# Offsets of the attention scores: split into two rounded parts, and turned by rounded products

## The chip, the cores and the metric

The kernel runs on one core of a Trainium2 chip. The metric is the device time of one execution in microseconds (us), lower is better. The engines of the core work side by side, each through its own list of instructions, and wait for each other by semaphores: TensorE (PE in the profile) multiplies matrices into PSUM, VectorE (DVE) and ScalarE (ACT) do the elementwise work, GpSimd (POOL) does a few elementwise operations on SBUF, and SyncE (SP) issues the DMAs.

## What is computed

One layer of a hybrid encoder on 256 tokens of width 1024, in float32: a mixer of three branches (differential attention, causal pooling, a Mamba-2 scan), cross-attention to 256 memory rows, and a mixture of 16 experts with two chosen per token. The part that the change touches is the attention of the first branch: 4 heads, each with two score maps, and one table of relative offsets that is added to both maps before the softmax.

```python
def diff_attention(q, k, v, lam, rel_table, subln_g, lam_init):
    ...
        bias = rel_table[rel_bucket(kpos[None, :] - qpos[:, None])]
        bias = jnp.transpose(bias, (2, 0, 1)).astype(jnp.float32)
        visible = (kpos[None, :] // CHUNK) <= (qpos[:, None] // CHUNK)
        s = jnp.einsum('bqhmd,bkhmd->bhmqk', qblk, k).astype(jnp.float32)
        s = s + bias[None, :, None]
        s = jnp.where(visible, s, -jnp.inf)
        p = jax.nn.softmax(s, axis=-1)
        attn = p[:, :, 0] - lam * p[:, :, 1]
```

## The kernel before

**The trunk.** The dense layers run as a stream of 80 weight chunks of 128 x 1024 values (`CHUNK`, in the order of `BLOCKS`). For each, SP loads the float32 weights into one of four buffers `raw`, ACT copies them to `wh` in the rounded type (`float32r`, L565), DVE subtracts to get the rest `wl` (L919), and PE makes three rounded products for each piece: high by high, rest by high, high by rest (L1410 to L1412). Splits run three chunks ahead of PE. Between chunks the engines do the work of the branches at places that the program writes out by hand: `SLOT` holds twelve places, one behind every second chunk of the gate blocks `g0` to `g5`, and all engines follow the same list.

**The attention.** In slots 0 to 3 PE makes the scores of heads 0 to 3 (`scores`), each into two PSUM banks, `pS1` and `pS0`, one per map. A bank has 384 columns in use: 256 for the second 128 queries (which see all 256 keys), 128 for the first 128 queries. L1515 puts q times k there, in unrounded float32. L1518 adds the offsets. They lie in SBUF as `toep` (128 x 4 x 256), one row per distance, which an anti-diagonal matrix of ones, `flip`, turns into place: four unrounded products per head, 256 columns and 128 columns for each map. The 128 columns are the columns 128 to 255 of the same `toep`. Then DVE takes the maxima (L981), ACT the exponentials (L611), DVE mixes the maps (L990 to L995), and PE transposes and multiplies by v in the following slots (L1526, L1534 to L1536).

**POOL.** POOL makes constants at the start (`flip` among them), computes reciprocal roots by a power (L509), and sets the unseen corner of `toep` to a large negative number (L522), on which PE waits once, in slot 0 (`toep_ready`). Its next operation after that is the squaring of the attention output (L528), behind head 3.

**Other names in the rows.** Between slot 0 and slot 1, PE makes the pooling products (L1583), ACT writes their rounded part (L704) and DVE their rest `al` (L1085); PE waits for that rest at the head of slot 1. While `toep` is made ready, DVE works through the softplus of the scan (L943 to L957, operations on 16 columns, each waiting for the one before), the normalization of the memory rows (L883) and the convolution (L935, L937). `big` holds the pooled rows and later the decay matrices of the scan (L1110 to L1133 on DVE, L535 on POOL, L1541 on PE). The experts follow from 290 us on (L1784, L1785, L1802), with weights in float32 that SP loads into 36 places, each as it comes free.

Of the kernel before, what the change touches and what calls it, by code (L numbers as in the profile page):

```python
# [6 lines left out]
F32 = mybir.dt.float32  # L7
F32R = mybir.dt.float32r
I32 = mybir.dt.int32
ALU = mybir.AluOpType  # L10
# [3 lines left out]
P = 128  # L14
S = 256
T = S // P
D = 1024
KD = D // P
EPS = 1e-6
HEADS = 4  # L20
QK = 64
VD = 128
SEEN = 64
# [14 lines left out]
LOW = -1e30  # L38
# [90 lines left out]
def program(nc, a, out):  # L129
    ctx = ExitStack()  # L130
    with ctx:
# [12 lines left out]
        def over_(base, name, shape, dt=F32, skip=0):  # L144

            return nc.alloc_sbuf_tensor_at(name, shape, dt, offset=home[base] + skip)
# [87 lines left out]
        px = big[:, 0:2048].rearrange("p (t h n) -> p t h n", t=T, h=XH)  # L234
        pxT = gflat[:, 0:2048].rearrange("p (m h n) -> p m h n", m=2, h=XH)
        wr = pr[:, 0:160].rearrange("p (k n) -> p k n", k=KD)
        sel = over_("toep", "sel", [P, 2, T, PER * CAP], F32R)
        sel_f32 = sel[:, :, :, :].bitcast(F32)
        row_half = (slice(0, CAP), slice(CAP, P))
# [29 lines left out]
        def s_(name):  # L269
            if name not in N:  # L270
                N[name] = sem(name)
            return N[name]
# [206 lines left out]
        def _(g):  # L479
# [39 lines left out]

            g.wait_ge(s_("rstd"), NORM["mem"] + T)  # L520
            g.wait_ge(s_("toep_in"), 16 * HEADS)
            g.memset(toep[64:P, :, S - SEEN:S], LOW).then_inc(s_("toep_ready"), 1)  # L522


            g.wait_ge(s_("o_copied"), 2 * HEADS)
# [881 lines left out]
        def _(pe):  # L1407
# [100 lines left out]
            def scores(h):  # L1508

                if h:  # L1510
                    pe.wait_ge(s_("score_exp"), 4 * h)
                blocks = [(t, w, lo, m, dst[:, 256 * (1 - t):256 * (1 - t) + w])
                          for t, w, lo in ((1, 256, 0), (0, 128, 128)) for m, dst in enumerate((pS1, pS0))]
                for t, w, _, m, d in blocks:
                    pe.matmul(d, qT[QK * m:QK * m + QK, h, P * t:P * t + P], kT[QK * m:QK * m + QK, h, 0:w],  # L1515
                              start=(t == 1), stop=False, skip_group_check=True)
                for t, w, lo, _, d in blocks:
                    mm = pe.matmul(d, flip[:, :], toep[:, h, lo:lo + w], start=False, stop=True, skip_group_check=True)  # L1518
                mm.then_inc(s_("scores_pe"), 1)

            def attn_T(h):
# [24 lines left out]
            for n in range(FIRST["xo0"]):  # L1546
# [38 lines left out]
                        if gi % 2:  # L1585
                            mm.then_inc(s_("pool_pe"), 1)
                if s == 0:
                    pe.wait_ge(s_("toep_ready"), 1)
                    for nm in ("q", "k"):
                        for half in range(2):  # L1590
                            pe.wait_ge(free[2 * (NAMES.index(nm) % 2) + half], NAMES.index(nm) // 2 + 1)
# [334 lines left out]
```

## Time and profile before

| | |
|---|---|
| runs | 519.15 us median of 3 (517.75, 519.15, 519.91) |
| profiled execution | 518.84 us, of which 517.0 us are the span of its instructions |
| PE busy | 495.0 us, 96% |
| DVE busy | 248.0 us, 48% |
| ACT busy | 196.1 us, 38% |
| POOL busy | 15.6 us, 3% |
| granted clock of PE | 0.99 of full speed on the mean |

The busy shares are means over parts with different limits, so they say little about a change in one part; the views below are cut to the part in question. PE's products are pipelined: the time of one in a row overlaps the next, and what a product costs is read from start to start. An idle time in brackets stands before the row's instruction, with what ended it. Each instruction in float32 that isn't rounded leaves two records.

### The profile page before, as it was taken

Reading aid. Unit: us, or ns where it says so; the run is one execution under the profiler, and the core shown is the slowest. Engines: PE = TensorE matmul, PEld = TensorE weight load, DVE = VectorE, ACT = ScalarE, POOL = GpSimd, SP = SyncE. Lnnn points to the kernel's source line nnn. Section 1 sums busy time; section 2 is a strip of 40 time slices with the busy share of each in tenths; the row PEclk is TensorE's granted clock in tenths of the full one; section 3 lists DMA queues with packets and bytes.
Section 4 is the critical chain, followed back from the end, with each engine's and each line's share of the span. In section 5 each row is a group of like instructions: output and inputs, shape, how many; then the busy total and the mean of one; then the engine's idle time right before and its main releaser. Section 6 shows DMA issues by size and latency. Waiting matters only on the chain.

```text
span 517.0 us, 7158 instructions
## 1 busy us (share of the span) xinstructions
PE 495.0 (96%) x2790; PEld 335.6 (65%) x2790; DVE 248.0 (48%) x469; ACT 196.1 (38%) x349; POOL 15.6 (3%) x30
## 2 busy tenths in 40 slices
PE   8999999989999999999999999999999999999882
PEld 7999998778888888898897534433443344333231
DVE  4764599876688689976565521111111111111113
ACT  6455657545626455355564212111211111111113
POOL 2000100000130000000100000000000000000000
PEclk9999999999999999999999999999999999999997
DMA  7887647443545548976959999999999999999972
GB/s 249 298 269 229 200 130 245 156 120 100 170 162 180 167 145 268 349 263 201 346 197 386 380 380 390 399 401 402 404 401 400 400 401 403 404 400 400 396 270 86
DMA packets 67002, 149.28 MB, mean 289 GB/s; under 512 B 8790, under 2 KB 14100, under 8 KB 66964
## 3 DMA queue, kind: packets, MB, share of 16 engines
q1 hardware_dynamic: 66948, 148.76, 79.8%
q8 instruction: 24, 0.39, 0.3%
q14 instruction: 14, 0.11, 0.1%
q10 hardware_dynamic: 16, 0.00, 0.0%
HBM read 147.69 MB, written 1.05 MB: 288 GB/s over the span
## 4 chain that ended last, share of the span: by engine, by line
issue 46%; PE 40%; DVE 9%; ACT 2%; DMA 1%; POOL 0%; POOLq 0%; ACTq 0%; DVEq 0%
PE bank L1410 11%; PE bank L1412 11%; PE bank L1411 11%; DVE wl L919 4%; PE bank L1433 1%; DVE xc L935 1%; PE bank L1518 1%; PE bank L1541 1%; DMA x<-in_x 1%; DVE al L905 1%; DVE big L965 1%; ACT wh L565 1%; PE bank L1515 0%; PE bank L1417 0%; DVE hm L883 0%
## 5 line engine op out<-in xcount | busy, mean ns | idle before, releaser
L919 DVE TENSOR_TENSOR wl<-raw,wh 128x1024 fp32r<-128x1024 f32 (+1 forms) x80 | 94.3, 1195 | 34.3 <-ACT wh L565 32.8
L565 ACT ACTIVATE wh<-raw 128x1024 fp32r<-128x1024 f32 (+1 forms) x80 | 82.1, 1042 | 65.7 <-PE bank L1412 50.2
L1410 PE MATMUL bank<-wh,ah 128*128 128x512 f32 (+2 forms) x248 | 95.2, 384 | 0.0
L1412 PE MATMUL bank<-wh,al 128*128 128x512 f32 (+2 forms) x248 | 93.3, 376 | 0.0
L1411 PE MATMUL bank<-wl,ah 128*128 128x512 f32 (+2 forms) x248 | 93.3, 376 | 0.0
L1412 PEld LDWEIGHTS bank<-wh,al 128*128 128x128 f32 x248 | 46.6, 188 | 8.6
L1410 PEld LDWEIGHTS bank<-wh,ah 128*128 128x128 f32 x248 | 46.7, 188 | 8.4 <-issue 0.3
L1411 PEld LDWEIGHTS bank<-wl,ah 128*128 128x128 f32 x248 | 46.7, 188 | 7.9
L1410 PE MATMUL bank<-ah,wh 128*128 128x256 f32 x160 | 45.8, 286 | 1.2 <-DVE wl L919 1.0
L1411 PE MATMUL bank<-al,wh 128*128 128x256 f32 x160 | 45.2, 283 | 0.0
L1412 PE MATMUL bank<-ah,wl 128*128 128x256 f32 x160 | 45.2, 283 | 0.0
L1342 DVE SCALAR_TENSOR_TENSOR y_lo<-bank,ant,y_hi 128x512 fp32r<-128x512 f32 x16 | 12.0, 750 | 69.0 <-ACT y_hi L817 69.0
L817 ACT ACTIVATE y_hi<-bank,ant 128x512 fp32r<-128x512 f32 x16 | 11.0, 687 | 72.0 <-PE bank L1802 67.7
L1410 PEld LDWEIGHTS bank<-ah,wh 128*128 128x128 f32 x160 | 30.6, 191 | 2.0 <-DVE wl L919 1.0
L1337 DVE TENSOR_TENSOR kT<-bank,kT 64x512 f32<-64x512 f32 x8 | 5.5, 689 | 53.4 <-ACT kT L812 53.4
L1411 PEld LDWEIGHTS bank<-al,wh 128*128 128x128 f32 x160 | 30.6, 192 | 0.1
L1412 PEld LDWEIGHTS bank<-ah,wl 128*128 128x128 f32 x160 | 30.6, 191 | 0.0
L1784 PE MATMUL bank<-wh_raw,expert_cols 128*64 128x512 f32 x60 | 27.6, 593 | 0.9 <-DMA wl_raw<-in_w_exp_up 0.9
L1784 PE MATMUL bank<-gates,expert_cols 128*64 128x512 f32 x60 | 27.4, 592 | 0.6 <-DMA gates<-in_w_exp_up 0.6
L1785 PE MATMUL bank<-wl_raw,expert_cols 128*64 128x512 f32 x60 | 27.6, 594 | 0.0
L1785 PE MATMUL bank<-gates,expert_cols 128*64 128x512 f32 x60 | 27.4, 593 | 0.0
L1337 DVE TENSOR_TENSOR normg<-bank,normg 64x512 f32<-64x512 f32 x8 | 5.5, 689 | 43.1 <-ACT normg L812 43.1
(338 smaller groups left out, 847.6 us busy)
## 6 DMA issues: line engine op xcount, KB each, us to landing
raw<-in_w_in SPq DMA_DIRECT2D x48, 512.0 KB, 4.6
gates<-in_w_exp_gate SPq DMA_DIRECT2D x15, 512.0 KB, 11.6
gates<-in_w_exp_up SPq DMA_DIRECT2D x15, 512.0 KB, 13.4
wh_raw<-in_w_exp_gate SPq DMA_DIRECT2D x15, 512.0 KB, 10.9
wl_raw<-in_w_exp_up SPq DMA_DIRECT2D x15, 512.0 KB, 12.0
raw<-in_w_branch SPq DMA_DIRECT2D x12, 512.0 KB, 4.6
ah_raw<-in_w_exp_gate SPq DMA_DIRECT2D x11, 512.0 KB, 10.6
al_raw<-in_w_exp_up SPq DMA_DIRECT2D x11, 512.0 KB, 12.6
```

The costliest lines, as they stand in the source:

```text
L565: act.activation(dst, src, ACT.Copy, scale=scale).then_inc(done, 1)
L817: act.activation(yh[:, :], src[:, :], ACT.Copy, scale=combs[:, p % 2:p % 2 + 1]).then_inc(s_("y_hi"), 1)
L905: dve.scalar_tensor_tensor(out=lo, in0=rest[kt // 2][:, 256 * (kt % 2):256 * (kt % 2) + 256], scalar=gain[:, kt:kt + 1], in1=hi.bitcast(F3 ...
L919: dve.tensor_tensor(wl[:, n % RING, 0:sz], raw[:, n % RING, 0:sz], wh[:, n % RING, 0:sz].bitcast(F32), ALU.subtract)\
L935: link(dve.scalar_tensor_tensor(out=xc[:, ct, :], in0=xr[:, ct, j:j + S], scalar=w(j), in1=xc[:, ct, :], op0=ALU.mult, op1=ALU.add))
L1337: dve.tensor_tensor(rows, src[r, :], rows, ALU.mult).then_inc(s_("act_rows"), 1)
L1342: dve.scalar_tensor_tensor(out=yl[:, :], in0=src[:, :], scalar=combs[:, p % 2:p % 2 + 1], in1=yh[:, :].bitcast(F32), op0=ALU.mult, op1=ALU ...
L1410: pe.matmul(dst, st[0], mv[0], start=start, stop=False, skip_group_check=True)
L1411: pe.matmul(dst, st[0], mv[1], start=False, stop=False, skip_group_check=True)
L1412: return pe.matmul(dst, st[1], mv[0], start=False, stop=stop, skip_group_check=True)
L1784: pe.matmul(dst[gate, :], st, gw[:, kk, :], start=(kt == 0), stop=(kt == KD - 1), skip_group_check=True)
L1785: mm = pe.matmul(dst[up, :], st, uw[:, kk, :], start=(kt == 0), stop=(kt == KD - 1), skip_group_check=True)
```

## The change

POOL first copies `flip` into a rounded `flip_r`, then splits the offsets: a copy to the rounded type (`bias_hi`) and the rest (`bias_lo`), in two pieces, 4 heads x 256 columns and 4 heads x 128 columns (the second piece is the columns 128 to 255 again, so that each head has its 384 columns in a row). All lie in parts of `gates` that nothing uses before the gate blocks are finished. The first use waits for three signals of POOL instead of one. PE then adds the offsets by two rounded products of 384 columns for each head and map, `bias_hi` and `bias_lo`, in place of two unrounded ones of 256 and 128.

```diff
+        bias_hi, bias_lo = (over_("gates", f"bias_{part}", [P, HEADS, 384], F32R, skip=4 * at)
+                            for part, at in (("hi", 3 * 512), ("lo", 3 * D + 2 * 512)))
+        flip_r = over_("gates", "flip_r", [P, P], F32R, skip=4 * (3 * 512 - P))
...
             g.wait_ge(s_("toep_in"), 16 * HEADS)
-            g.memset(toep[64:P, :, S - SEEN:S], LOW).then_inc(s_("toep_ready"), 1)
+            link(g.memset(toep[64:P, :, S - SEEN:S], LOW))
+            g.tensor_copy(flip_r[:, :], flip[:, :]).then_inc(s_("toep_ready"), 1)
+            for at, lo in ((0, 0), (256, P)):
+                dst, src = slice(at, at + S - lo), toep[:, :, lo:S]
+                link(g.tensor_copy(bias_hi[:, :, dst], src))
+                g.tensor_tensor(bias_lo[:, :, dst], src, bias_hi[:, :, dst].bitcast(F32), ALU.subtract)\
+                    .then_inc(s_("toep_ready"), 1)
...
-                for t, w, lo, _, d in blocks:
-                    mm = pe.matmul(d, flip[:, :], toep[:, h, lo:lo + w], start=False, stop=True, skip_group_check=True)
+                for dst in (pS1, pS0):
+                    for part in (bias_hi, bias_lo):
+                        mm = pe.matmul(dst[:, 0:384], flip_r[:, :], part[:, h, :], start=False, stop=part is bias_lo, skip_group_check=True)
                 mm.then_inc(s_("scores_pe"), 1)
...
-                    pe.wait_ge(s_("toep_ready"), 1)
+                    pe.wait_ge(s_("toep_ready"), 3)
```

PE, slot 0 (head 0), before: the score products, the offset products, and the first product of the next weight chunk.

```order
L1515 MATMUL bank<-kT,qT 128x256 [waits bank_free_2,bank_free_1,bank_free_3,bank_free_0,toep_ready]
L1515 MATMUL bank<-kT,qT 128x256
L1515 MATMUL bank<-kT,qT 128x128 x2
L1518 MATMUL bank<-toep,flip 128x256 x2
L1518 MATMUL bank<-toep,flip 128x128 x2
L1410 MATMUL bank<-wh,ah_52 128x512 [waits lo_done]
```

The same place after; the other three heads have the same form.

```order
L1524 MATMUL bank<-kT,qT 128x256 [waits bank_free_2,bank_free_1,bank_free_3,bank_free_0,toep_ready]
L1524 MATMUL bank<-kT,qT 128x256
L1524 MATMUL bank<-kT,qT 128x128 x2
L1528 MATMUL bank<-bias_hi,flip_r 128x384
L1528 MATMUL bank<-bias_lo,flip_r 128x384
L1528 MATMUL bank<-bias_hi,flip_r 128x384
L1528 MATMUL bank<-bias_lo,flip_r 128x384
L1419 MATMUL bank<-wh,ah_52 128x512 [waits lo_done]
```

Four products stay four, in another type and width; nothing else on PE changes its place. POOL, from the powers of the first two normalizations to the squaring of the attention output, before:

```order
L509 TENSOR_TENSOR small<-small 128x1 [waits mean_square] x4
L522 MEMSET toep 64x4x64 [waits toep_in,rstd]
L528 TENSOR_TENSOR xc<-o_rows 128x1024 [waits xst_ready,silu_done,o_copied]
```

And after:

```order
L512 TENSOR_TENSOR small<-small 128x1 [waits mean_square] x4
L525 MEMSET toep 64x4x64 [waits toep_in,rstd]
L526 CAST flip_r<-flip 128x128 [waits pool_step]
L529 CAST bias_hi<-toep 128x4x256
L530 TENSOR_TENSOR bias_lo<-toep,bias_hi 128x4x256 [waits pool_step]
L529 CAST bias_hi<-toep 128x4x128
L530 TENSOR_TENSOR bias_lo<-toep,bias_hi 128x4x128 [waits pool_step]
L537 TENSOR_TENSOR xc<-o_rows 128x1024 [waits xst_ready,silu_done,o_copied]
```

Five operations have come in between the memset and the squaring; `pool_step` is POOL's own count, by which it waits for its operation before.

## Rows read from the trace of the kernel before

**Rows 1.** Busy us by stretch: PE, weight loads, DVE, ACT, POOL; clock, DMA share, GB/s
```profile
62.00:93.00 31.00, 30.41 (x187) 26.95 (x185) 29.71 (x59) 21.27 (x28) 0.31 (x2) 1.00 0.62 188
93.00:105.00 12.00, 9.69 (x49) 7.84 (x48) 9.87 (x27) 5.07 (x14) 0.00 (x0) 1.00 0.39 126
105.00:257.00 152.00, 151.89 (x840) 130.94 (x840) 115.89 (x167) 78.33 (x133) 9.32 (x7) 1.00 0.63 206
...
470.00:500.00 30.00, 25.63 (x121) 9.29 (x118) 2.88 (x4) 4.09 (x8) 0.00 (x0) 1.00 1.03 391
```

**Rows 2.** PE in order of time: start us, us, what, idle before
```profile
67.24 0.39 PE L1410 MATMUL bank<-ah,wh 128*128 128x256 f32 x1 [0.20 <-DVE wl L919]
```

**Rows 3.** PE in order of time, heads 0 and 1
```profile
93.91 1.57 PE L1518 MATMUL bank<-toep,flip 128*128 128x256 f32 x8
95.24 0.48 PE L1410 MATMUL bank<-wh,ah 128*128 128x512 f32 x1
...
105.03 0.55 PE L1526 MATMUL bank<-ident,gain_b 128*128 128x128 f32 x3 [2.34 <-DVE al L1085]
...
106.37 1.57 PE L1518 MATMUL bank<-toep,flip 128*128 128x256 f32 x8
107.70 0.48 PE L1410 MATMUL bank<-wh,ah 128*128 128x512 f32 x1
```

**Rows 4.** PE in order of time, rounded products of 512 and 264 columns
```profile
45.99 0.39 PE L1412 MATMUL bank<-wh,al 128*128 128x512 f32 x1
46.22 0.28 PE L1410 MATMUL bank<-wh,ah 128*128 128x264 f32 x1
...
50.47 0.28 PE L1412 MATMUL bank<-wh,al 128*128 128x264 f32 x1
```

**Rows 5.** DVE, ACT and PE in order of time behind head 1
```profile
107.98 1.15 DVE L981 TENSOR_REDUCE small<-bank 128x1 f32<-128x256 f32 x4 [0.43 <-PE bank L1518]
...
116.79 1.15 DVE L981 TENSOR_REDUCE small<-bank 128x1 f32<-128x256 f32 x4 [1.46 <-PE bank L1518]
...
135.75 1.06 ACT L565 ACTIVATE wh<-raw 128x1024 fp32r<-128x1024 f32 x1 [0.94 <-PE bank L1412]
...
146.78 1.42 DVE L1110 TENSOR_TENSOR big<-bank,small 128x512 f32<-128x512 f32 x2 [0.58 <-PE bank L1541]
...
161.90 2.36 DVE L919 TENSOR_TENSOR wl<-raw,wh 128x1024 fp32r<-128x1024 f32 x2
...
163.42 0.39 PE L1410 MATMUL bank<-wh,ah 128*128 128x512 f32 x1
```

**Rows 6.** POOL in order of time
```profile
62.06 0.31 POOL L522 MEMSET toep<- 64x256 f32 x1
140.58 1.90 POOL L528 TENSOR_TENSOR xc<-o_rows 128x1024 f32<-128x1024 f32 x1 [78.21 <-ACT o_rows L623]
144.02 2.55 POOL L509 TENSOR_TENSOR small<-small 128x8 f32<-128x8 f32 x1 [1.54 <-DVE small L1104]
148.40 1.10 POOL L535 TENSOR_SCALAR_AFFINE_SELECT big<-big 128x1024 f32<-128x1024 f32 x1 [1.83 <-DVEq L1111]
...
255.20 1.61 POOL L509 TENSOR_TENSOR small<-small 128x2 f32<-128x2 f32 x1 [65.76 <-DVE small L899]
279.78 0.70 POOL L509 TENSOR_TENSOR small<-small 128x2 f32<-128x2 f32 x1 [22.97 <-DVE small L899]
```

**Rows 7.** DVE in order of time, beside three of POOL's operations
```profile
143.84 2.35 DVE L919 TENSOR_TENSOR wl<-raw,wh 128x1024 fp32r<-128x1024 f32 x2
...
148.34 1.42 DVE L1114 TENSOR_TENSOR big<-bank,small 128x512 f32<-128x512 f32 x2
...
255.03 2.35 DVE L919 TENSOR_TENSOR wl<-raw,wh 128x1024 fp32r<-128x1024 f32 x2
```

**Rows 8.** Stretches with a lower granted clock, columns as in rows 1
```profile
281.00:286.00 5.00, 5.00 (x11) 2.20 (x11) 4.00 (x23) 2.01 (x4) 0.00 (x0) 0.66 1.04 412
...
511.00:517.00 6.00, 0.00 (x0) 0.00 (x0) 0.88 (x2) 1.33 (x2) 0.00 (x0) 0.50 0.49 178
```

More of the change, by code:

```diff
@@ L1511, in scores @@
                     pe.wait_ge(s_("score_exp"), 4 * h)
-                blocks = [(t, w, lo, m, dst[:, 256 * (1 - t):256 * (1 - t) + w])
-                          for t, w, lo in ((1, 256, 0), (0, 128, 128)) for m, dst in enumerate((pS1, pS0))]
-                for t, w, _, m, d in blocks:
+                blocks = [(t, w, m, dst[:, 256 * (1 - t):256 * (1 - t) + w])
+                          for t, w in ((1, 256), (0, 128)) for m, dst in enumerate((pS1, pS0))]
+                for t, w, m, d in blocks:
                     pe.matmul(d, qT[QK * m:QK * m + QK, h, P * t:P * t + P], kT[QK * m:QK * m + QK, h, 0:w],
                               start=(t == 1), stop=False, skip_group_check=True)
-                for t, w, lo, _, d in blocks:
-                    mm = pe.matmul(d, flip[:, :], toep[:, h, lo:lo + w], start=False, stop=True, skip_group_check=True)
+                for dst in (pS1, pS0):
+                    for part in (bias_hi, bias_lo):
+                        mm = pe.matmul(dst[:, 0:384], flip_r[:, :], part[:, h, :], start=False, stop=part is bias_lo, skip_group_check=True)
                 mm.then_inc(s_("scores_pe"), 1)
```

## The prediction

> **What bounds the kernel now.** Read the stretches first [rows 1], then the edges of the stretch that the change touches. From 105 to 257 us TensorE (PE) is busy 151.89 of 152 us: there the time is PE's, and what is taken off PE comes off the end. From 62 to 93 us the figures of VectorE (DVE) matter: it is busy 29.71 of 31 us, and what is missing are the gaps between small operations that wait for each other. PE is nearly full there too (30.41), but it runs on DVE's heels: at 67.24 us it waits for a weight split by DVE [rows 2]. From 93 to 105 us both have holes, and the one that decides stands at 105.03 [rows 3]: PE has waited 2.34 us for DVE's rest part of the pooled columns (L1085). So up to 105 us the chain runs through DVE, after 105 through PE. At the far end, 470 to 500 us, the DMA engines are at share 1.03 (391 GB/s) and PE is busy 25.63 of 30 [rows 1]: the expert weights bound the end. Their loads are issued as buffers come free, and those come free by work behind 105 us; a shift of the trunk therefore moves the stream of weights, and the end, by the same amount. I take the shift through to the end one to one.
>
> **The products on PE.** Per head the four old offset products (L1518) hold PE from 93.91 to 95.24, again from 106.37 to 107.70, so 1.33 us [rows 3]. The new ones are four rounded products of 384 columns. Rounded products step 0.23 us at 512 columns (45.99 to 46.22) and 0.121 us at 264 (46.22 to 50.47 is 35 steps) [rows 4]; in between, 384 columns come to 0.121 + 0.109 x 120 / 248 = 0.17 us, so 0.69 us for four. Saved per head: 0.64 us. The change from unrounded to rounded work costs a little once per head, before as after, only at another place. Loading the weights hides as it does between all rounded products.
>
> **Where the saving counts.** Head 0 lies at 93.9, ahead of the wait that DVE ends at 105.03. DVE comes to the maxima of head 0 only behind its own work, so PE just waits 2.98 instead of 2.34 us: worth 0. Heads 1, 2 and 3 lie where PE bounds: 3 x 0.64 = 1.92 us. Does something else become late? DVE waits for the offsets of head 1 for 0.43 us and of head 2 for 1.46 [rows 5], so behind head 2 its own chain is 1.28 us earlier; head 3 finds it still 0.64 behind PE's gain. ScalarE (ACT) takes that up at 135.75, where it waits 0.94 us for PE; from there the splits follow PE by the full 1.92. The tightest place later is PE's chunk at 163.42 against the pair of splits that starts at 161.90, whose first is done near 163.1: 0.3 us apart. But that chain of DVE begins at 146.78, waiting 0.58 us for PE's products (L1541), so it moves along. I keep 1.92.
>
> **The five new operations on POOL.** They follow the memset of `toep` at 62.06 [rows 6], in order: a copy of 128 columns, a copy of 1024, a subtraction of 1024, a copy of 512, a subtraction of 512. The scores need them at 93 us; queued behind them on POOL is only the squaring at 140.58. As a wait they cost nothing, with over 20 us to spare. Their length by rows: a subtraction of 1024 has two inputs like L528, 1.90 us; a copy of 1024 has one like L535, 1.10 us; the halves some 1.0 and 0.6; the small copy 0.3, by the memset. Together 4.9 us, from 62.4 to about 67.4.
>
> What they do to DVE is the term that decides. The trace shows that the two exclude each other. POOL's power of two columns takes 0.70 us at 279.78 and 1.61 us at 255.20, where DVE has begun a split (L919, both inputs in SBUF) at 255.03 [rows 6, 7]: POOL stood for 0.91 us, until that split was over. The power of eight columns at 144.02 took 2.55 us and looks the same. In the other direction no row decides. None has POOL stream 1024 columns while DVE wants two inputs from SBUF: L528 ran while DVE waited, and at 148.40 (L535) DVE's second operand came from PSUM. So the cost to DVE is bounded from both sides: 0 (the second split behind 144.02 ran beside the power; the pair took its usual 2.35 us) and 4.9 us, POOL's whole time. Less than 0 is excluded, since nothing is taken from DVE. I take a value near the top: two or eight columns are read in a moment, but 1024 columns are read through the whole operation, and it is the same door at which POOL stood for 0.91 us. DVE is full from 62 on, first with pairs of tiny operations (softplus), every second with two SBUF inputs, then with splits: it meets POOL's operation within 0.2 us and gets one short operation in between two of POOL's. Five times some 0.15 us run free: 4.9 - 0.7 = 4.2 us that DVE is later. PE sits on DVE's heels at 67.24, so it cannot cover this, and up to 105 us DVE has no idle time of its own to take it up: +4.2 us.
>
> On this door the Trainium skill ("SBUF — State Buffer", Who interferes with whom) says that a VectorE instruction with two SBUF inputs and a GpSimd instruction that reads SBUF lock each other out, for the whole instruction of whichever came first. The half that POOL waits agrees with the 1.61 us row. "For the whole instruction" does not agree with the second split at 144.02, which by it would have started over 1 us late. By the rule at its word the sum has +4.2 to +4.9 here; by the 144.02 row alone it has 0.
>
> **The sum.** +4.2 - 1.92 = +2.3 us. On the profiled execution (span 517.0, time 518.84) that is 521.1; the runs shown have a median of 519.15, 0.3 more, and with it I forecast **521.4 us**.
>
> **The rivals.**
> - *POOL and DVE do not hinder each other (0.20).* Then only the products count: -1.92, 517.2 us. For it: the 2.35 us pair beside the power, and DVE undisturbed beside L535 (1.42 us for two, as at 146.78). Against it: the 0.91 us that POOL stood.
> - *They hinder each other in part (0.10)*, where POOL gives the door back between pieces: DVE loses 0.5 to 3.4 us, 517.7 to 520.6.
> - *POOL's rounded outputs are slow (0.12).* No row has POOL write the rounded type. If rounding makes its copies and subtractions half as long again, DVE loses 5 to 7 us, and the kernel ends at 522.3 to 524.3, slower. This passes 0.5% from a DVE loss of 4.5 us. ACT and DVE write the rounded type without loss, which speaks against it.
> - *The clock (0.06).* Without a DVE loss PE's wait before 105.03 grows to 2.98 us. After PE's last product the granted clock is down to 0.50 (1.2 GHz) from 511 us on, and in the thin stretch from 281 to 286 it is 0.66 on the mean [rows 8]. It was 1.00 through the 2.34 us wait [rows 1]. A mean of 0.66 over 5 us is 3.4 us at 0.50, so PE would lose 1.7: 518.9. In my forecast the long wait lies at 67 us instead; a fall there costs the same 1.7 us, but PE has 2.98 us of waiting before 105 to pay it from.
> - *The products do not get faster (0.02)*: at the old pace 1536 columns take 2.66 us, +1.33 for each of three heads, 4 us slower than now without any loss on DVE, 523.2.
>
> **How the numbers follow.** The forecast's case has 0.50, with a DVE loss of 3.4 to 4.9, 520.6 to 522.2. Half a per cent is 2.6 us, about what a measurement of this kernel can tell from none: 516.6 to 521.7. Of the 0.50 some 0.35 lie within it and 0.15 above; slow outputs and products that gain nothing add 0.13 above. No blocking, partial and the clock lie within it, but for 0.03 below. Faster 0.03, within 0.69, slower 0.28. The range goes from 516.9 (no blocking, with run to run spread) to 523.5 (most of the slow outputs).
>
> **What the profile after would show.** The two subtractions on POOL, DVE's operations between 62 and 68 us with single ones of 1 to 2 us instead of 0.2, or as many idle holes; softplus ending near 70 instead of 66; PE's wait at 67.24 grown from 0.20 to over 4; the wait for L1085 ending near 109.2 with about 3 us; offset groups of 0.69 us, and from there to the end one and the same shift of +2.3. If softplus still ends at 66, the first rival holds, and the wait ends at 105.0. My forecast is wrong if DVE's loss is small, if POOL's operations are not about 1.1 and 1.9 us, or if the shift does not reach the end.

## The result, and the profile after

The changed kernel takes 521.71 us (median of 12 runs, 519.05 to 522.83); the kernel before, run beside it, 518.75 us (12 runs, 517.61 to 519.97). The ratio is 1.0046, 95% interval 1.0031 to 1.0060: slower by 2.4 us (1.6 to 3.1). A second set on another occasion (after_again, below) gave 1.0047. The forecast was +2.3 us and 521.4. (The two medians alone lie 3.0 us apart. Here and below a difference that stands beside a ratio is worked out from the ratio.)

The profiled execution of after took 519.05 us (span 517.3). It is the shortest of its 12, only 0.3 above the span of before; what that means comes further down. The places are read first.

POOL in order of time, the five new operations (before: [rows 6]); columns are start us, us, engine, line, operation, out<-in:

```profile
62.40 0.33 POOL L526 CAST flip_r<-flip 128x128 fp32r<-128x128 f32 x1
62.68 1.04 POOL L529 CAST bias_hi<-toep 128x1024 fp32r<-128x1024 f32 x1
63.80 2.43 POOL L530 TENSOR_TENSOR bias_lo<-toep,bias_hi 128x1024 fp32r<-128x1024 f32 x1
66.16 0.62 POOL L529 CAST bias_hi<-toep 128x512 fp32r<-128x512 f32 x1
66.86 1.31 POOL L530 TENSOR_TENSOR bias_lo<-toep,bias_hi 128x512 fp32r<-128x512 f32 x1
```

DVE in order of time at the same place, operations of 16 columns of softplus, and the split that follows:

```profile
62.82 0.92 DVE L958 TENSOR_TENSOR small<-small 128x16 f32<-128x16 f32 x1
63.78 0.18 DVE L959 TENSOR_SCALAR small<-small 128x16 f32<-128x16 f32 x1
63.99 2.27 DVE L958 TENSOR_TENSOR small<-small 128x16 f32<-128x16 f32 x1
66.30 0.52 DVE L959 TENSOR_SCALAR small<-small 128x16 f32<-128x16 f32 x1
66.85 0.18 DVE L958 TENSOR_TENSOR small<-small 128x16 f32<-128x16 f32 x1
67.06 1.14 DVE L959 TENSOR_SCALAR small<-small 128x16 f32<-128x16 f32 x1
...
70.09 1.22 DVE L928 TENSOR_TENSOR wl<-raw,wh 128x1024 fp32r<-128x1024 f32 x1
```

An operation of this form takes 0.18 us where nothing holds it. Four took 0.92, 2.27, 0.52 and 1.14. Each begins while one of POOL's four large operations is under way and ends with it (63.74 and 63.72; 66.26 and 66.23; 66.82 and 66.78; 68.20 and 68.17). Taken off at 0.18 each, they are 0.74 + 2.09 + 0.34 + 0.96 = 4.13 us. Between two held operations DVE does one free one or none, and the small copy of 128 columns at 62.40 held nothing. The split behind softplus starts at 70.09; the same split of the kernel before starts at

```profile
65.97 1.22 DVE L919 TENSOR_TENSOR wl<-raw,wh 128x1024 fp32r<-128x1024 f32 x1
```

so DVE lost 4.12 us, and the four held operations account for it.

PE in order of time, with the idle time before an operation and what ended it, at the places of [rows 2] and [rows 3]:

```profile
71.36 0.58 PE L1419 MATMUL bank<-ah,wh 128*128 128x256 f32 x1 [4.35 <-DVE wl L928]
...
109.14 0.55 PE L1536 MATMUL bank<-ident,gain_b 128*128 128x128 f32 x3 [2.25 <-DVE al L1094]
...
110.47 0.44 PE L1528 MATMUL bank<-bias_hi,flip_r 128*128 128x384 f32 x1
110.75 0.34 PE L1528 MATMUL bank<-bias_lo,flip_r 128*128 128x384 f32 x1
...
111.27 0.39 PE L1419 MATMUL bank<-wh,ah 128*128 128x512 f32 x1
...
133.87 0.49 PE L1536 MATMUL bank<-ident,gain_b 128*128 128x128 f32 x3
```

The 0.20 us wait of [rows 2] has become 4.35. The wait that DVE ends at 105.03 in [rows 3] ends at 109.14, +4.11. The offset group of a head is 110.47 to 111.27, 0.80 us instead of 1.33; its first step is 0.28, the three others 0.17 or 0.18. The product at 133.87 is that of 131.53 in the kernel before:

```profile
131.53 0.49 PE L1526 MATMUL bank<-ident,gain_b 128*128 128x128 f32 x3
```

From the wait to there PE needs 24.73 us instead of 26.50, 1.77 less for three heads. The shift is +4.11 - 1.77 = +2.34 at 133.87.

### The profile page after: what moved, and what is told of

The parts are those of the page before. It is cut to its first block, busy times and chain, and to the rows that moved or that the text cites. A ratio compares the mean times of both kernels' runs of the same rounds, so it can differ in the third digit from the quotient of the medians.

```text
span 517.3 us, 7131 instructions
## 1 busy us (share of the span) xinstructions
PE 492.3 (95%) x2774; PEld 334.5 (65%) x2774; DVE 252.1 (49%) x469; ACT 196.2 (38%) x349; POOL 21.2 (4%) x35
## 4 chain that ended last, share of the span: by engine, by line
issue 46%; PE 41%; DVE 10%; ACT 2%; POOL 0%; POOLq 0%; ACTq 0%; DVEq 0%
PE bank L1419 11%; PE bank L1421 11%; PE bank L1420 11%; DVE wl L928 3%; PE bank L1426 2%; PE bank L1442 1%; DVE xc L944 1%; DVE small L958 1%; PE bank L1551 1%; DVE al L914 1%; DVE big L974 1%; ACT wh L574 1%; PE bank L1528 1%; DVE small L959 1%; PE bank L1524 0%
```

## Where the shift of the profiled execution goes

Behind the trunk the shift of +2.34 holds up to the gather for the router (269.64 against 267.32 in before, +2.32), is +1.79 at the first expert product, and +0.94 at the end. PE and DVE in order of time, after:

```profile
292.27 0.64 PE L1794 MATMUL bank<-zs,expert_cols 128*64 128x512 f32 x1
...
511.95 0.88 DVE L1412 TENSOR_SCALAR scaled<-hm,small 128x512 f32<-128x512 f32 x2 [0.22 <-POOL small L512]
```

and the same two operations before:

```profile
290.48 0.64 PE L1784 MATMUL bank<-zs,expert_cols 128*64 128x512 f32 x1
...
511.01 0.88 DVE L1403 TENSOR_SCALAR scaled<-hm,small 128x512 f32<-128x512 f32 x2 [0.22 <-POOL small L509]
```

The four DMA issues of the output then took 3.00 us in before's execution and 2.36 in after's, which leaves +0.3 of the span. Between 269 and 292 the execution of before had a stretch at the lower clock (0.66 on the mean from 281 to 286, [rows 8]) and that of after had none: its row from 283.3 to 288.3, columns as in [rows 1], has a granted clock of 1.00.

```profile
283.30:288.30 5.00, 4.57 (x18) 2.30 (x17) 3.98 (x23) 2.02 (x4) 0.00 (x0) 1.00 1.04 410
```

This is one execution against one. Two further profiled executions, one of each kernel, had their shift at the end as well: after_again against before_again +2.79 at the gather for the router, +2.31 at the first expert product, and a span of 520.7 against 518.3. In this pair too the kernel before had the lower clock near 285 us (0.73 on the mean from 281 to 286) and the changed kernel had not (1.00), and in both pairs the shift is 0.5 us smaller behind that place. Together with the two ratios of 1.0046 and 1.0047, both from several runs, this says that the shift reaches the end on the average, and that most of what the first two spans lack is chance between executions. Why the shift shrank by another 0.85 us between 292 and 511, in the stream of expert weights, isn't settled.

## The experiments

### The two halves of the change apart

**split_only** keeps POOL's five operations and gives PE back its old products.

```diff
+                blocks4 = [(t, w, 128 * (1 - t), m, d) for t, w, m, d in blocks]
...
-                for dst in (pS1, pS0):
-                    for part in (bias_hi, bias_lo):
-                        mm = pe.matmul(dst[:, 0:384], flip_r[:, :], part[:, h, :], start=False, stop=part is bias_lo, skip_group_check=True)
+                for t, w, lo, m, d in blocks4:
+                    mm = pe.matmul(d, flip[:, :], toep[:, h, lo:lo + w], start=False, stop=True, skip_group_check=True)
```

> POOL's five operations as in the changed kernel, in the same place, and PE's offset products as in the kernel before (bias_hi, bias_lo and flip_r are made and not used). Theory (POOL's reading operations hold up DVE between 62 and 68 us, and the products gain 1.8 us back): DVE's softplus ends 4.1 us later, PE's wait at 67 us is 4.3 us, and the time is 4.1 us above the kernel before, about 522.9. Rival (the loss comes with the new products or the longer wait for them, not with POOL): no difference from the kernel before.

Measured: 524.61 us (5 runs) against 519.73 (18 runs), ratio 1.0081, interval 1.0052 to 1.0109, so +4.2 us. PE in order of time:

```profile
71.77 0.58 PE L1419 MATMUL bank<-ah,wh 128*128 128x256 f32 x1 [4.35 <-DVE wl L928]
...
110.23 0.55 PE L1536 MATMUL bank<-ident,gain_b 128*128 128x128 f32 x3 [1.09 <-DVE al L1094]
...
136.73 0.49 PE L1536 MATMUL bank<-ident,gain_b 128*128 128x128 f32 x3
```

The wait at 71.77 is the same 4.35 us, and 110.23 to 136.73 is 26.50 us, as in the kernel before. So the loss belongs to POOL's operations and the saving to the products. By the ratios the loss alone is +4.2 and both together +2.4, which would give the products 1.8 us; but the intervals (+2.7 to +5.7, +1.6 to +3.1) are wide, and the firmer figure for the products is 26.50 against 24.73 us in the traces.

This execution lost more than the 4.1 us. Counted from the memset of `toep` (62.45 here, 62.02 in after) the second wait ends after 47.78 us, in after after 47.12. Behind the wait of 4.35 us the granted clock stayed at 0.50 from 70.8 to 77.6 us, twice as long as in after, so PE came late to the next wait (1.09 us are left of it). It was at 0.50 again from 286 to 292.7. So not all that this execution lost is DVE's loss; how it stands in the four others isn't known.

**split_early** is the other half: the products stay as in after, and the memset and the five operations stand ahead of POOL's roots for the normalization of the memory, before softplus.

```diff
             for t in range(T):
                 norm_rstd("h", t, rs, ss)
-            for t in range(T):
-                norm_rstd("mem", t, mem_rs, mem_ss)
-
-
-            g.wait_ge(s_("rstd"), NORM["mem"] + T)
             g.wait_ge(s_("toep_in"), 16 * HEADS)
             link(g.memset(toep[64:P, :, S - SEEN:S], LOW))
...
                 g.tensor_tensor(bias_lo[:, :, dst], src, bias_hi[:, :, dst].bitcast(F32), ALU.subtract)\
                     .then_inc(s_("toep_ready"), 1)
+
+            for t in range(T):
+                norm_rstd("mem", t, mem_rs, mem_ss)
```

> The changed kernel with POOL's memset and its five operations moved ahead of POOL's reciprocal roots for the memory rows, so that they start when the offsets have landed, near 43 us, where DVE has idle time of 1 to 2.7 us between its splits. Theory: DVE's loss falls into that idle time, softplus ends at 66 us as before the change, and the gain of the products (1.8 us) reaches the end: 1.8 us below the kernel before, about 517.0. Rival (the 1.8 us are lost on the way or the rounded products gain nothing): as the kernel before. Second rival (DVE has no real slack at 43 us): above it by 1 to 2 us.

Measured: 519.06 us (12 runs) against 519.73 (18), ratio 0.999, interval 0.9972 to 1.0008. The expected 517.0 was missed: DVE does lose something here. POOL, then DVE, then PE, in order of time:

```profile
50.38 2.15 POOL L525 TENSOR_TENSOR bias_lo<-toep,bias_hi 128x512 fp32r<-128x512 f32 x1
```

```profile
48.29 6.46 DVE L926 TENSOR_TENSOR wl<-raw,wh 128x528 fp32r<-128x528 f32 x4 [2.42 <-ACT wh L572]
```

```profile
68.70 0.39 PE L1417 MATMUL bank<-ah,wh 128*128 128x256 f32 x1 [0.95 <-DVE wl L926]
...
106.50 0.55 PE L1534 MATMUL bank<-ident,gain_b 128*128 128x128 f32 x3 [2.93 <-DVE al L1092]
...
131.24 0.49 PE L1534 MATMUL bank<-ident,gain_b 128*128 128x128 f32 x3
```

Softplus runs undisturbed there, and the wait of 4.35 us is 0.95. The operations meet four of DVE's splits instead, which take 6.46 us with their pauses (5.59 in before, 47.58 to 53.17). Now POOL is held too: the subtraction of 512 columns takes 2.15 us, 1.31 in after. Of the 4.1 us some 0.75 is left (PE's wait 0.95 instead of 0.20). The products give the same 1.76 us (106.50 to 131.24 is 24.74). The sum is -1.0 us, the measured ratio -0.5 with an interval from -1.5 to +0.4. So the loss isn't the work on POOL as such: it depends on what DVE does at that moment.

### What the meeting costs DVE

**writes_only**: POOL writes the same tiles with twelve large memsets and reads nothing; in all they are longer than the operations they replace (8.9 us against 5.4 for the two copies and two subtractions). PE has its old products. The kernel leaves out the rounded and the rest parts; nobody reads the tiles.

```diff
-            g.tensor_copy(flip_r[:, :], flip[:, :]).then_inc(s_("toep_ready"), 1)
+            g.memset(flip_r[:, :].bitcast(F32), 0.0).then_inc(s_("toep_ready"), 1)
             for at, lo in ((0, 0), (256, P)):
-                dst, src = slice(at, at + S - lo), toep[:, :, lo:S]
-                link(g.tensor_copy(bias_hi[:, :, dst], src))
-                g.tensor_tensor(bias_lo[:, :, dst], src, bias_hi[:, :, dst].bitcast(F32), ALU.subtract)\
-                    .then_inc(s_("toep_ready"), 1)
+                dst = slice(at, at + S - lo)
+                for _ in range(2):
+                    link(g.memset(bias_hi[:, :, dst].bitcast(F32), 0.0))
+                for _ in range(3):
+                    link(g.memset(bias_lo[:, :, dst].bitcast(F32), 0.0))
+                g.memset(bias_lo[:, :, dst].bitcast(F32), 0.0).then_inc(s_("toep_ready"), 1)
```

> POOL's five operations replaced by memsets of the same widths, twelve of 1024 or 512 columns and one of 128 (no offsets are split; PE's products as in the kernel before). POOL is as long busy or longer, but only writes. Theory (it is POOL's reading that DVE's second SBUF input meets): DVE's operations with two inputs keep 0.18 us; only its one-input scalar operations can be held up. If any POOL operation holds DVE, both kinds are held and softplus ends 4 us or more late. If writes hold nothing, softplus ends at 66 us.

Measured, one run: 521.51 us. POOL and DVE in order of time:

```profile
63.07 1.97 POOL L530 MEMSET bias_hi<- 128x1024 f32 x2
```

```profile
63.14 0.92 DVE L961 TENSOR_SCALAR small<-small 128x16 f32<-128x16 f32 x1
64.09 0.18 DVE L960 TENSOR_TENSOR small<-small 128x16 f32<-128x16 f32 x1
64.30 0.77 DVE L961 TENSOR_SCALAR small<-small 128x16 f32<-128x16 f32 x1
```

The operations with two inputs in SBUF (L960) take their 0.18 us throughout. Those with one input and a constant (L961) are held six times, 0.76 to 0.92 us each, to the end of the memset that runs. Counted from the memset of `toep`, the split behind softplus begins 3.91 us later than in before (62.56 to 70.38 against 62.06 to 65.97), so writes alone can cost DVE as much as the real operations did. The prediction calls the way to SBUF that POOL and DVE share a door. It saw half of it, POOL's reads against DVE's second input; POOL's writes hold the one-input operations as well. The rows of before had a trace of this: the first L950, at 62.17 beside the memset of `toep` (62.06 to 62.37), took 0.23 us and ended at 62.40, where every other one took 0.18. In after both kinds were held (L958 twice, L959 twice); POOL's copies and subtractions read and write. On this the Trainium skill ("SBUF — State Buffer", Who interferes with whom) says that a subtraction or product of two SBUF inputs contends with a GpSimd instruction that reads, not with one that only writes, and that `tensor_scalar` can enter a mode that takes both ports; the rows agree in that L960 was free and L961 was held; in which mode L961 ran they don't show.

**pieces** cuts the two copies and the two subtractions into one for each head, 16 operations instead of 4.

```diff
             for at, lo in ((0, 0), (256, P)):
-                dst, src = slice(at, at + S - lo), toep[:, :, lo:S]
-                link(g.tensor_copy(bias_hi[:, :, dst], src))
-                g.tensor_tensor(bias_lo[:, :, dst], src, bias_hi[:, :, dst].bitcast(F32), ALU.subtract)\
-                    .then_inc(s_("toep_ready"), 1)
+                for h in range(HEADS):
+                    dst, src = slice(at, at + S - lo), toep[:, h, lo:S]
+                    link(g.tensor_copy(bias_hi[:, h, dst], src))
+                    ins = g.tensor_tensor(bias_lo[:, h, dst], src, bias_hi[:, h, dst].bitcast(F32), ALU.subtract)
+                    if h + 1 < HEADS:
+                        link(ins)
+                ins.then_inc(s_("toep_ready"), 1)
```

> The changed kernel with POOL's two copies and two subtractions cut into one per head: sixteen operations in place of four, each waiting for the one before. If DVE is held for the whole of one POOL operation, single DVE operations last as long as the pieces (0.3 to 0.7 us instead of 0.9 to 2.3), DVE gets one operation in between each, and the sum of its loss stays near 4 us or falls a little. If the loss is a fixed price for one meeting of the two, it grows with the count, to 10 us or more.

Measured, one run: 521.79 us. DVE and POOL in order of time:

```profile
63.19 0.60 DVE L961 TENSOR_TENSOR small<-small 128x16 f32<-128x16 f32 x1
...
67.99 1.21 DVE L931 TENSOR_TENSOR wl<-raw,wh 128x1024 fp32r<-128x1024 f32 x1
```

```profile
68.05 1.47 POOL L531 TENSOR_TENSOR bias_lo<-toep,bias_hi 128x128 fp32r<-128x128 f32 x1
```

No operation of softplus is held for more than one piece (0.60 us at most), and softplus ends 2 us late instead of 4. But seven pieces are still there when the splits begin, and now DVE holds POOL: a subtraction of 128 columns takes 1.47 us, from the start of a split of 1.21. PE's wait at 69.26 is 2.42 us, that for L1097 ends at 107.95. Counted from the memset of `toep` (61.87) that wait ends after 46.08 us, against 42.97 in before and 47.12 in after: DVE's loss is 3.1 us instead of 4.1. So cutting into pieces gained 1 us at this place, as the expectation allowed ("falls a little"); small pieces let the engines alternate, but POOL is at it until 75.1 us instead of 68.2. That nothing of it shows in the time is no evidence: it is one run, and the granted clock was down to 0.50 behind both waits (70 to 74 and 108 to 115 us).

### What head 0 is worth

**early_head0** is split_early with the new products in head 0 alone.

```diff
-                for dst in (pS1, pS0):
+                if h == 0:
+                    for dst in (pS1, pS0):
...
+                else:
+                    for t, w, m, d in blocks:
+                        lo = 128 * (1 - t)
+                        mm = pe.matmul(d, flip[:, :], toep[:, h, lo:lo + w], start=False, stop=True, skip_group_check=True)
```

> As split_early, but only head 0 has the new products, heads 1 to 3 the old ones. Theory (head 0 lies ahead of a wait that DVE ends, so its saving is worth nothing): the offset group of head 0 is 0.8 us, the wait for al ends at 106.5 as in split_early and has grown from 2.3 to about 2.9 us less what DVE's start moves, and from there to the last score group it takes 26.5 us as in before. Rival (head 0's saving counts too): the wait for al ends some 0.5 us earlier than in split_early, near 106.0.

Measured, one run: 519.42 us. PE in order of time:

```profile
105.63 0.55 PE L1539 MATMUL bank<-ident,gain_b 128*128 128x128 f32 x3 [2.93 <-DVE al L1092]
...
114.50 0.49 PE L1539 MATMUL bank<-ident,gain_b 128*128 128x128 f32 x3
...
132.12 0.49 PE L1539 MATMUL bank<-ident,gain_b 128*128 128x128 f32 x3
```

The wait has grown from 2.34 to 2.93 us by head 0's 0.59, and behind it everything takes as long as before: 26.49 us, 8.81 from head to head (8.22 in after). The wait ends at 105.63 and not at 106.50 because this whole execution ran earlier: counted from the memset of `toep` (43.76 here, 44.64 in split_early) it ends after 61.87 and 61.86 us. So in the traces head 0's saving is worth nothing.

### Less to split

Since head 0 gains nothing, its split can go. **lean_early** splits heads 1 to 3 once (768 columns, no copy of the shared 128), ahead of the roots, with rounded products of 256 and 128 columns; **lean_in_place** is the same at after's place on POOL, and its edit is shown.

```diff
-            for at, lo in ((0, 0), (256, P)):
-                dst, src = slice(at, at + S - lo), toep[:, :, lo:S]
-                link(g.tensor_copy(bias_hi[:, :, dst], src))
-                g.tensor_tensor(bias_lo[:, :, dst], src, bias_hi[:, :, dst].bitcast(F32), ALU.subtract)\
-                    .then_inc(s_("toep_ready"), 1)
+            link(g.tensor_copy(bias_hi[:, :, :], toep[:, 1:4, :]))
+            g.tensor_tensor(bias_lo[:, :, :], toep[:, 1:4, :], bias_hi[:, :, :].bitcast(F32), ALU.subtract)\
+                .then_inc(s_("toep_ready"), 1)
...
+                for t, w, m, d in blocks:
+                    lo = 128 * (1 - t)
+                    if h == 0:
+                        mm = pe.matmul(d, flip[:, :], toep[:, h, lo:lo + w], start=False, stop=True, skip_group_check=True)
+                    else:
+                        for part in (bias_hi, bias_lo):
+                            mm = pe.matmul(d, flip_r[:, :], part[:, h - 1, lo:lo + w], start=False, stop=part is bias_lo, skip_group_check=True)
```

> Heads 1 to 3 alone get the rounded products, head 0 keeps its unrounded ones; POOL splits 768 columns once, ahead of its reciprocal roots for the memory rows, and the 384 columns of a bank are covered by products of 256 and 128 columns (two parts each, eight per head). POOL is busy for about 3 us from 44.6, between two splits of DVE at 45 and 48 us. Theory (head 0 is worth nothing, the loss is the meeting of POOL with DVE): DVE loses under 0.5 us, heads 1 to 3 give 1.7, the time is 1.3 to 1.8 us below the kernel before. Rival (head 0 counts as well, or DVE loses wherever POOL reads): at most 1 us below it, like split_early.

> The same as lean_early, but POOL's two operations of 768 columns stand at the place of the changed kernel, behind the memset at 62 us. Theory: DVE loses what they take, 0.8 + 1.5 to 1.8 us plus a little for the small copy, about 2.3 us instead of 4.1, PE's wait at 67 us is about 2.5 us, and the time is 0.6 us above the kernel before, inside the noise. Rival (a fixed price per meeting with DVE, or the products of 384 columns matter): the loss stays at 4 us.

Measured: lean_early 518.37 us (12 runs) against 519.91 (26), ratio 0.9976, interval 0.9961 to 0.9991, so -1.25 us. The same kernel once more, lean_early_again: 518.14 (12) against 519.77 (23), ratio 0.9973, interval 0.9949 to 0.9998.

> The kernel of lean_early once more, beside wide3_early on one chip. If its gain of 1.25 us is real, the ratio is again 0.996 to 0.999; if it was spread between executions, 1.000.

lean_in_place: 519.43 us (10 runs), ratio 1.0016, interval 0.9993 to 1.0039. PE in order of time, lean_early_again and then lean_in_place:

```profile
67.69 0.38 PE L1415 MATMUL bank<-ah,wh 128*128 128x256 f32 x1 [0.16 <-DVE wl L924]
```

```profile
69.67 0.39 PE L1417 MATMUL bank<-ah,wh 128*128 128x256 f32 x1 [2.28 <-DVE wl L926]
...
107.49 0.55 PE L1538 MATMUL bank<-ident,gain_b 128*128 128x128 f32 x3 [2.36 <-DVE al L1092]
...
109.39 0.22 PE L1530 MATMUL bank<-bias_hi,flip_r 128*128 128x128 f32 x1
...
109.79 0.45 PE L1417 MATMUL bank<-wh,ah 128*128 128x512 f32 x1
...
132.82 0.49 PE L1538 MATMUL bank<-ident,gain_b 128*128 128x128 f32 x3
```

Early, DVE loses nothing that PE notices: 0.16 us of wait, 0.20 in before. In place, half the work on POOL costs half the loss (wait 2.28). The eight narrow products save 1.17 us (107.49 to 132.82 is 25.33 against 26.50), less than the 1.77 of four wide ones: a product of 128 columns steps 0.10 us (four take from 109.39 to 109.79), hardly less than one of 256 (four from 108.82 to 109.39, the first included).

**wide3_early** combines the two: heads 1 to 3, early, products of 384 columns.

```diff
-                dst, src = slice(at, at + S - lo), toep[:, :, lo:S]
+                dst, src = slice(at, at + S - lo), toep[:, 1:4, lo:S]
...
+                if h:
+                    for dst in (pS1, pS0):
+                        for part in (bias_hi, bias_lo):
+                            mm = pe.matmul(dst[:, 0:384], flip_r[:, :], part[:, h - 1, :], start=False, stop=part is bias_lo, skip_group_check=True)
+                else:
...
```

> Heads 1 to 3 only, split ahead of POOL's roots as in lean_early, but with the products of 384 columns as in after: POOL copies and subtracts 768 columns, then 384 more. Head 0 keeps its old products. Theory (saving is PE's, loss is the time in which POOL's reads meet DVE): the wait for al ends at 105.0 to 105.4 with 2.3 us, the stretch from there to the end of the scores is 24.7 us instead of 26.5, so 1.5 to 1.8 us below before (ratio about 0.997), and 0.3 to 0.6 below lean_early. Rival 1 (the extra copy and subtraction meet DVE's four splits from 48.3 us on, as in split_early): the wait ends at 105.8 or later and the gain is at most 1.0 us. Rival 2 (the saving is given back behind the trunk): the shift is there at the end of the scores and the ratio is 1.000.

Measured: 517.44 us (12 runs, 515.66 to 520.64) against 519.77 (23), ratio 0.9976, interval 0.9953 to 0.9999. PE in order of time:

```profile
104.97 0.82 PE L1539 MATMUL bank<-ident,gain_b 128*128 128x128 f32 x3 [2.35 <-DVE al L1092]
...
114.78 0.49 PE L1539 MATMUL bank<-ident,gain_b 128*128 128x128 f32 x3
...
131.23 0.49 PE L1539 MATMUL bank<-ident,gain_b 128*128 128x128 f32 x3
```

The wait ends at 104.97, so DVE lost nothing. From head to head it is 8.22 us (114.78 to 131.23 is 16.45 for two), the full saving. The stretch behind the wait, 104.97 to 131.23, is 26.26 and not the expected 24.7 us; this execution had the lower clock there (0.78, 0.50 and 0.87 from 104 to 110 us, next section). By medians it is the fastest kernel of the study, by ratio it can't be told from lean_early: what the wide products save more (0.6 us) is less than the intervals resolve. Both beat the kernel before by 1.25 to 1.4 us, and with the +2.4 of after they lie about 3.6 below it (an estimate: they were not run beside it, only beside the kernel before).

### What chance does to one execution

**after_again** and **before_again** are the two kernels unchanged, on another occasion.

> The changed kernel once more, for a second trace and on one chip with the others. Theory: +4.1 us by DVE and -1.8 us by the products, 2.3 us above the kernel before; the trace with the time of a median run shows the thin stretch of routing near 285 us at half clock, as the kernel before does, and the shift of 2.3 us reaching the experts undiminished.

> The kernel before once more, for a second trace: is its granted clock in the thin stretch near 282 us always 0.50, and where does it lie against the first trace there? If the clock there makes the difference between single runs, a run with full clock is 0.5 to 2 us shorter.

Measured: after_again 522.25 us (7 runs) against 519.91 (26), ratio 1.0047, interval 1.0027 to 1.0067; before_again, one run, 519.98. Stretches with granted clock (third column from the right) in before_again; after_again has 0.73 from 108 to 112 us:

```profile
104.00:108.00 4.00, 2.81 (x13) 2.17 (x14) 3.56 (x6) 0.89 (x2) 0.00 (x0) 0.72 0.00 0
108.00:112.00 4.00, 4.00 (x18) 3.31 (x18) 1.32 (x5) 1.21 (x6) 0.00 (x0) 0.85 0.69 148
```

Right behind the wait for DVE (2.36 us in before_again, 2.09 in after_again) the granted clock falls to 0.50 (1.2 GHz) for a while: in before_again 0.28 x 4 + 0.15 x 4 = 1.72 us are missing at full clock, 3.4 us at half. The stretch from that wait to the end of the scores then takes 28.14 us instead of 26.50 in before_again and 26.25 instead of 24.73 in after_again, 1.5 to 1.6 us more. In the first two executions the clock there was 1.00. So both kernels can have it or not, after a wait of the same length, and two profiled executions can differ by 1.6 us for that alone. Of the other executions lean_early, lean_early_again, wide3_early and pieces had such a fall at this place and lean_in_place, split_early and early_head0 had none, after waits of 2.35 to 2.97 us. What decides it isn't settled. The other thing that was expected of after_again, half clock near 285 us, didn't come: its clock is 1.00 there.

## Why the prediction was right

Step by step, as it put them:

- **DVE bounds up to 105, PE behind it.** Held. The loss on DVE appears whole at PE's wait (4.35) and at the end of the next one (+4.11); what PE saves behind that one comes off, what it saves ahead of it doesn't.
- **POOL's operations.** Taken as 0.3, 1.10, 1.90, 1.0 and 0.6 us, in all 4.9; measured 0.33, 1.04, 2.43, 1.31 and 0.62, in all 5.7. The copies were right. The subtractions were too low by 0.5 and 0.3, and this is the operation's own time and not the meeting: one of 768 columns took 1.87 us beside softplus in lean_in_place, and 1.85 in lean_early, where DVE was idle until its last 0.3 us. POOL, then DVE in lean_early:

```profile
46.07 1.85 POOL L523 TENSOR_TENSOR bias_lo<-toep,bias_hi 128x768 fp32r<-128x768 f32 x1
```

```profile
47.63 0.86 DVE L924 TENSOR_TENSOR wl<-raw,wh 128x528 fp32r<-128x528 f32 x1 [2.33 <-ACT wh L570]
```

  L528, the row they came from, squares one tile (`o_rows` stands in it as both inputs) and writes unrounded values; which of the two makes it shorter is open. So the third rival was right in part: a subtraction is 28% longer than the row (2.43 against 1.90), where the rival had half as long again for copies and subtractions both.
- **The blocking.** Forecast 4.2, measured 4.12. The picture was right in its parts too: DVE gets one short operation in between two of POOL's, once none. But that 4.2 came out so close is luck in part. Two terms were off and cancelled: POOL's operations took 5.73 us and not 4.9, and DVE ran free for 5.73 - 4.12 = 1.6 us of them and not for 0.7.
- **Only two-input operations take the door.** This was too narrow, as writes_only shows: half of softplus are operations with one input, and POOL's writes hold those. In the sum it matters little: by the narrow view the two L959 would have run free, and the L958 behind each would have been held instead, from some 0.2 us later (an estimate from the rows).
- **The counter-evidence from 144.02.** The prediction took the 2.35 us pair of splits beside the power of eight columns [rows 6, 7] as a case against blocking for a whole instruction, and that reading holds. A power of one column takes 0.56 us with DVE idle (at 5.78), one of two columns 0.70 (at 279.78), so one of eight takes some 1.5 (an estimate, 0.14 for each column more). It ended at 146.57, which is 1.5 us behind the end of the first split (143.84 + 1.22 = 145.06) and only 0.38 behind the end of the second (146.19). So POOL stood for the first split and worked beside the second, which took its usual time. Softplus shows the same in before: L946, with two SBUF inputs, took 0.18 us in the middle of POOL's second power (61.45 to 62.01). POOL, then DVE:

```profile
60.94 1.07 POOL L509 TENSOR_TENSOR small<-small 128x1 f32<-128x1 f32 x2 [53.03 <-DVE small L878]
```

```profile
61.54 0.18 DVE L946 TENSOR_TENSOR small<-small 128x16 f32<-128x16 f32 x1
```

  What the prediction made of it fits the rows too: POOL's operations on one to eight columns left the door free, those on hundreds of columns held it to their end. The Trainium skill's sentence in "SBUF — State Buffer", Who interferes with whom, that whoever issues first has the shared pair for the whole instruction, is written there of VectorE's modes that take both ports. The large copies and subtractions of this case behave by it (16 columns took 2.27 us beside a subtraction of 2.43), the powers do not. That the powers differ because they read only for a moment is argued from these rows and not tested.
- **The products.** Forecast 0.64 us per head, measured 0.59 from head to head (8.81 to 8.22), 1.77 instead of 1.92 for three. The step of 0.17 was right; the first of the four takes 0.28, since it follows unrounded work. The prediction counted this as paid "before as after, only at another place". It is nearly so: the first step of the next chunk fell from 0.31 (107.70 to 108.01) to 0.23.
- **Head 0 is worth 0.** Shown by early_head0. The wait in after was 2.25 us, though, not 2.98. PE came to it at 106.89 instead of 102.69, 4.20 late, where the wait at 71.36 and head 0 make 4.15 - 0.59 = 3.56. The granted clock fits that, columns as in [rows 1]:

```profile
67.00:72.00 5.00, 0.65 (x4) 0.64 (x4) 4.66 (x14) 1.55 (x2) 1.17 (x1) 0.89 0.00 0
72.00:77.00 5.00, 5.00 (x35) 5.00 (x35) 4.93 (x7) 1.11 (x2) 0.00 (x0) 0.77 0.57 155
```

  The clock fell behind the 4.35 us wait, as the fourth rival said it might, and it was paid from the wait at 109.14. It cost the end nothing. In split_early, with 1.00 in both stretches, the second wait is 2.93; in split_only, with twice as long at 0.50, it is 1.09 and ends 0.7 us late.
- **The sum.** +2.3 was forecast; the ratio gives +2.4 (1.6 to 3.1). The loss on DVE carries it. That it was forecast 0.1 us too high, and the saving of the products 0.15 too high, is less than that interval.
- **The shift reaches the end.** On the average of the runs, yes; "one and the same shift" in the profiled execution, no (+2.34, +1.79, +0.94, +0.3). The prediction took one execution's end for more certain than it is.

## What to carry to other kernels

Work given to POOL because it is idle can be paid by DVE. In this case it was, where POOL streamed hundreds of columns while DVE had operations with all their inputs in SBUF. Look not at POOL's timeline but at what DVE does in those microseconds, and where DVE runs a chain of tiny operations count most of the length of POOL's (here 4.1 of 5.7 us). Move such work to where DVE waits or is behind nobody, give POOL only what pays (here not head 0, whose saving ended in a wait), and look for the first wait behind the edit before adding savings up.

## What the runs showed of the hardware that was not expected

- POOL's memsets, which read nothing, hold DVE's operations with one SBUF input and a constant (0.76 to 0.92 us for 16 columns that else take 0.18) and leave those with two inputs alone (0.18).
- A meeting can hold POOL too: in pieces, POOL's copy of 128 columns took 1.17 us beside DVE's operations of 1024 columns, against 0.28 at 67.69 beside the tiny ones.
- POOL's power of one or eight columns holds no operation of DVE (L946 0.18 us beside one of 0.55, a split 1.22 beside one of eight columns), though it waits for a split that has begun.
- Rounded products of 128 columns step 0.10 us and those of 256 only 0.12, those of 384 columns 0.17: eight narrow products for one head (108.82 to 109.79) cost 0.97 us, four wide ones 0.80, with the same columns in all.
- The granted clock falls to 1.2 GHz for about 3.4 us behind a wait of 2.1 to 2.4 us in some executions and not in others of the same kernel, at 1.5 to 1.6 us in the two that were worked out; behind the wait of 4.34 or 4.35 us it fell in after, after_again and split_only (there for 6.8 us), and so it did in writes_only (4.12) and pieces (2.42).
